# Over-full experts change places with the last four of 64, and the row sums of the expert steps get other PSUM banks

## The diff under test

- Chunks are now right-aligned in the four places of the chunk step. An expert whose first chunk stands in place h changes places with expert 60+h in the order of the pairs, if its number is 6 to 59; `table[96:160]` holds the resulting order, and the loads of pairs 3 to 31 take their experts from it. Pairs 0 to 2 keep theirs.
- The chunk step uses the weights that pairs 30 and 31 left in the four buffers. Where a place of the chunk step wants another expert than the buffer holds, `load_again` fetches gate, up and down by an indirect load; otherwise its index is out of bounds and nothing is fetched. Twelve such loads are always issued. The three ordinary experts' loads for the chunk step and the one indirect are gone.
- DVE computes the swap in `more_chunks`, moves the columns of exchanged experts among the first 18 (`swap_columns`) and places the rows by the new order (`place_rows`).
- The six row sums write `ps_S1`, `ps_P0`, `ps_P1`, `ps_T0`, `ps_T1`, `ps_S1`, and the last six `ps_S1`, `ps_P0`, `ps_P1`, `ps_T0`, `ps_T1`, `ps_V0`, with other waits to match; the down products no longer wait for the adds.

```diff
@@ -1009,18 +1016,23 @@
             for n in range(2 * EARLY + 3, FIXED):
                 gather(n, n % 2)
 
-            def load_fourth(to, matrix, signal):
-
-                pool.indirect_dma_start(to, None, matrix, bass.IndirectOffsetOnAxis(ap=idx[:, 2:3], axis=0),
+            def load_again(h, part, matrix, signal):
+
+                pool.indirect_dma_start(ew[h][:, part * 2048:(part + 1) * 2048], None, matrix,
+                                        bass.IndirectOffsetOnAxis(ap=idx[:, 2 + h:3 + h], axis=0),
                                         bounds_check=E * P - 1, oob_is_err=False).then_inc(signal, 16)
 
             pool.wait_ge(flag_ready, 2)
-            pool.wait_ge(gate_done, PAIRS)
-            load_fourth(ew[3][:, 0:2048], a["w_e_gate"][0].rearrange("e (p k) f -> (e p) (k f)", p=P), fourth_loaded["gate"])
-            pool.wait_ge(up_done, PAIRS)
-            load_fourth(ew[3][:, 2048:4096], a["w_e_up"][0].rearrange("e (p k) f -> (e p) (k f)", p=P), fourth_loaded["up"])
-            pool.wait_ge(down_done, 2 * PAIRS)
-            load_fourth(ew[3][:, 4096:6144], a["w_e_down"][0].rearrange("e (p m) n -> (e p) (m n)", p=P), fourth_loaded["down"])
+            for two in range(2):
+                pool.wait_ge(gate_done, PAIRS - 1 + two)
+                for h in (2 * two, 2 * two + 1):
+                    load_again(h, 0, a["w_e_gate"][0].rearrange("e (p k) f -> (e p) (k f)", p=P), again_loaded["gate"])
+                pool.wait_ge(up_done, PAIRS - 1 + two)
+                for h in (2 * two, 2 * two + 1):
+                    load_again(h, 1, a["w_e_up"][0].rearrange("e (p k) f -> (e p) (k f)", p=P), again_loaded["up"])
+                pool.wait_ge(down_done, 2 * (PAIRS - 1 + two))
+                for h in (2 * two, 2 * two + 1):
+                    load_again(h, 2, a["w_e_down"][0].rearrange("e (p m) n -> (e p) (m n)", p=P), again_loaded["down"])
             pool.wait_ge(xg_loaded[0], 16 * (FIXED // 2 + 1))
             pool.wait_ge(xg_loaded[1], 16 * (FIXED // 2))
             with if_more(pool):
...
-                if j == 0:
-                    load_pair(PAIRS, 0, e[0:2])
-                    load_pair(PAIRS + 1, 1, e[2:3])
-                    return
                 sp.wait_ge(gate_done, PAIRS + j)
                 for h in range(4):
                     sp.dma_start(ew_gate[h], w_eg[bass.ds(e[h], 1)].rearrange("e (p k) f -> p (e k) f", p=P)).then_inc(gate_loaded[h // 2], 16)
@@ -875,11 +882,11 @@
             sp.wait_ge(done["P"], done_at("P", "sh", 3))
             sp.dma_start(tokens, a["consts"][:, NCST:NCST + T]).then_inc(tokens_loaded, 16)
 
-            with sp.Fori(1, PAIRS // 2) as i:
-                for q in range(2):
-                    load_pair(i * 2 + q, q, [(i * 2 + q) * 2, (i * 2 + q) * 2 + 1])
+            for n in range(2, FIRST_MOVED // 2):
+                load_pair(n, n % 2, [2 * n, 2 * n + 1])
             sp.wait_ge(flag_ready, 1)
-            load_chunks(0)
+            for n in range(FIRST_MOVED // 2, PAIRS):
+                load_pair(n, n % 2, [sp.value_load(table[0:1, at:at + 1], min_val=0, max_val=E - 1) for at in (96 + 2 * n, 97 + 2 * n)])
             with if_more(sp):
                 for j in range(1, MORE // 4):
                     load_chunks(j)
...
@@ -698,8 +709,8 @@
             return [(h * CHUNK_CAP, CHUNK_CAP, h) for h in range(4)] if quad else [(h * CAP, CAP, 2 * q + h) for h in range(2)]
 
         LAST_SUMS = [0, 2, 4, 1, 3, 5]
-        last_tiles = [ps["V"][0], ps["S"][1], ps["P"][0]]
-        tiles = [ps["V"][0], ps["V"][1], ps["S"][1]]
+        tiles = [ps["S"][1], ps["P"][0], ps["P"][1], ps["T"][0], ps["T"][1], ps["S"][1]]
+        last_tiles = [ps["S"][1], ps["P"][0], ps["P"][1], ps["T"][0], ps["T"][1], ps["V"][0]]
         scaled = [R_A[:, j * D:(j + 1) * D] for j in range(TT)]
         squares = R_A[:, 6144:6144 + D]
         row_sum, neg_mean, square_sum = rt[:, 2, 0:6], rt[:, 2, 8:8 + TT], rt[:, 2, 16:16 + TT]
...
@@ -1197,12 +1209,14 @@
                 elif k == 1:
                     pe.wait_ge(chunks_ready, 1)
                     mm(ps["S"][1][0:E, 0:1], cc("strict")[0:E, 0:E], chunks[0:E, :], start=True, stop=True)
-                    mm(ps["S"][1][:, P:P + E], cc("ones")[0:E, 0:P], chunks_of[0:E, :], start=True, stop=True).then_inc(chunks_done, 1)
+                    mm(ps["S"][1][:, P:P + E], cc("ones")[0:E, 0:P], chunks_of[0:E, :], start=True, stop=True)
+                    mm(ps["S"][1][:, P + E:P + E + 1], cc("ones")[0:E, 0:P], chunks[0:E, :], start=True, stop=True).then_inc(chunks_done, 1)
                 else:
                     pe.wait_ge(begun_ready, 1)
                     mm(ps["S"][1][0:1, P:P + MORE], cc("tok")[0:E, 0:1], is_in[0:E, :], start=True, stop=True)
                     mm(ps["S"][1][0:1, P + MORE:P + MORE + 1], cc("ones")[0:E, 0:1], chunks[0:E, :], start=True, stop=True)
-                    mm(ps["S"][1][:, 256:258], cc("ones")[0:E, 0:P], fourth[0:E, :], start=True, stop=True).then_inc(chunks_done, 1)
+                    mm(ps["S"][1][:, 256:264], cc("ones")[0:E, 0:P], in_quad[0:E, :], start=True, stop=True)
+                    mm(ps["S"][1][:, 320:320 + E], cc("ones")[0:E, 0:P], place_of[0:E, :], start=True, stop=True).then_inc(chunks_done, 1)
 
             def out_products(st, k0, k1):
...
@@ -1409,6 +1423,7 @@
             def turn(n, q, count):
 
                 pe.wait_ge(xg_loaded[q], 16 * count)
+                pe.wait_ge(added, 6 * n)
                 if not isinstance(n, int):
                     pe.wait_ge(xgT_ready, 2 * n)
                 xv = xg[q].rearrange("c (d k) -> c k d", k=KD)
@@ -1428,14 +1443,15 @@
                                   start=False, stop=(m == 1))
                 return last
 
-            def step(n, q, loaded, quad=False, turned=None, listed=False, lists=LISTED, sums=True, fourth=False):
+            def step(n, q, loaded, quad=False, turned=None, listed=False, lists=LISTED, sums=True, again=False):
 
                 pe.wait_ge(xgT_ready, 2 * n + 2)
+                pe.wait_ge(added, 6 * n + 3)
                 for sems, w, bank, finished, m in ((gate_loaded, ew_gate, ps["P"][0], gate_done, "gate"), (up_loaded2, ew_up, ps["P"][1], up_done, "up")):
                     for c, at in loaded:
                         pe.wait_ge(sems[c], at)
-                    if fourth:
-                        pe.wait_ge(fourth_loaded[m], 16)
+                    if again:
+                        pe.wait_ge(again_loaded[m], 64)
                     for k in range(KD):
                         for r, wide, h in strips(q, quad):
                             last = mm(bank[r:r + wide, 0:256], xgT[q][:, k, r:r + wide], w[h][:, k, :], start=(k == 0), stop=(k == KD - 1))
@@ -1450,10 +1466,13 @@
                 if sums:
                     pe.wait_ge(pieces_ready, 2 * n + 2)
                     pe.wait_ge(back_ready, n + 1)
+                    pe.wait_ge(added, 6 * n + 6)
                     for k in range(6):
-                        if k >= 2:
-                            pe.wait_ge(added, 6 * n + 4 + k)
-                        sum_pieces(tiles[k % 3], back[1 - q], k, isinstance(n, int) and LATER_DOWN.get(n) == k).then_inc(summed, 1)
+                        if k in (3, 4) and turned is not None:
+                            pe.wait_ge(xgT_ready, 2 * n + k)
+                        if k == 5:
+                            pe.wait_ge(added, 6 * n + 7)
+                        sum_pieces(tiles[k], back[1 - q], k, isinstance(n, int) and LATER_DOWN.get(n) == k).then_inc(summed, 1)
                 else:
                     pe.sem_inc(summed, 6)
                 pe.wait_ge(hidT_ready, n + 1)
@@ -1461,10 +1480,9 @@
                     slot_tokens(n + 3, 1 - q)
                 for c, at in loaded:
                     pe.wait_ge(down_loaded[c], at)
-                if fourth:
-                    pe.wait_ge(fourth_loaded["down"], 16)
+                if again:
+                    pe.wait_ge(again_loaded["down"], 64)
                 for half in range(2):
-                    pe.wait_ge(added, 6 * n + 10 + half)
                     for m in range(2):
                         for r, wide, h in strips(q, quad):
                             last = mm(ps["V"][half][r:r + wide, :], hidT[:, m, r:r + wide],
@@ -1485,27 +1503,26 @@
             for n in range(2 * EARLY, PAIRS):
                 step(n, n % 2, [(n % 2, 32 * (n // 2 + 1))], turned=(n + 1) // 2 + 1)
             chunks_n = chunk_count(pe)
-            step(PAIRS, 0, [(0, 32 * (PAIRS // 2 + 1)), (1, 32 * (PAIRS // 2) + 16)], quad=True, fourth=True)
-
-            def last_sums(n):
+            step(PAIRS, 0, [(0, 32 * (PAIRS // 2)), (1, 32 * (PAIRS // 2))], quad=True, again=True)
+
+            def last_sums(n, turned):
 
                 pe.wait_ge(back_ready, n + 1)
                 pe.wait_ge(added, 6 * n + 6)
+                pe.wait_ge(xgT_ready, turned)
                 for m, k in enumerate(LAST_SUMS):
```

(90 more changed lines are left out.)

## The program it belongs to

```python
def moe_ffn(x, w_router, router_bias, w_e_gate, w_e_up, w_e_down, w_s_gate, w_s_up, w_s_down):
    b, s, d = x.shape
    t = x.reshape(-1, d)
    scores = jax.nn.sigmoid((t @ w_router).astype(jnp.float32))
    sel = scores + router_bias.astype(jnp.float32)
...
    _, e_idx = lax.top_k(jnp.where(e_mask, sel, -jnp.inf), TOP_K)
    w = jnp.take_along_axis(scores, e_idx, axis=1)
    w = w / jnp.sum(w, axis=-1, keepdims=True) * ROUTED_SCALE
    gate = jnp.sum(jax.nn.one_hot(e_idx, N_EXPERTS, dtype=jnp.float32) * w[..., None], axis=1)
...
    def expert_step(acc, ew):
        wg, wu, wd, g_col = ew
        hid = jax.nn.silu(t @ wg) * (t @ wu)
        return acc + g_col[:, None] * (hid @ wd), None

    routed, _ = lax.scan(expert_step, jnp.zeros_like(t), (w_e_gate, w_e_up, w_e_down, gate.T))
    shared = (jax.nn.silu(t @ w_s_gate) * (t @ w_s_up)) @ w_s_down
    return (routed + shared).reshape(b, s, d)

def post_norm_block(h, mixer_out, ln1_g, ln1_b, ln2_g, ln2_b, moe_w):
    x1 = layer_norm(ALPHA * h + mixer_out, ln1_g, ln1_b)
    return layer_norm(ALPHA * x1 + moe_ffn(x1, *moe_w), ln2_g, ln2_b)
```

## Baseline

| what | before |
|---|---|
| median of 3 runs | 1045.03 us (1041.67 to 1045.28) |
| the profiled execution, its own time | 1045.7 us |
| its span in the profile | 1043.9 us |
| granted TensorE clock, mean | 0.985 |
| PE busy | 999.1 us (96%) |
| DVE busy | 546.4 us (52%) |
| DMA moved | 313.64 MB, mean 300 GB/s |
| the chain that ended last, by engine | PE 80%, DMA 11%, DVE 5%, issue 2% |
| loads of w_e_gate, w_e_up, w_e_down | 67 each, of 1,024 KB |

### Profiler output for the unedited kernel

The page is one execution under the profiler, slowest core; times in us unless marked ns, Lnnn a source line. Parts: engine busy times, 40 slices in busy tenths (PEclk is TensorE's granted clock), DMA queues, the critical chain, the costliest instruction groups (busy, mean ns, idle before and its releaser), DMA issues.

```text
span 1043.9 us, 17129 instructions
## 1 busy us (share of the span) xinstructions
PE 999.1 (96%) x6281; PEld 658.9 (63%) x6281; DVE 546.4 (52%) x1396; ACT 181.9 (17%) x365; POOL 118.6 (11%) x145
## 2 busy tenths in 40 slices
PE   9999999999999999999999999999999999999954
PEld 4499569889788755467656555555555555555632
DVE  2445137777677333368665454455455445445327
ACT  1421224444333100010010110110111111010102
POOL 4240000030220000001035300000000000000000
PEclk9999999999999999999999999999999999999988
DMA  9633353654878698571899999999999999999961
GB/s 332 227 108 129 104 178 115 169 164 178 296 236 278 216 335 324 231 226 46 351 375 395 385 420 421 420 422 420 420 420 421 421 420 421 420 420 420 419 251 62
DMA packets 83517, 313.64 MB, mean 300 GB/s; under 512 B 14009, under 2 KB 24849, under 8 KB 57593
## 3 DMA queue, kind: packets, MB, share of 16 engines
q1 hardware_dynamic: 64432, 273.75, 66.8%
q0 software_dynamic: 8896, 19.69, 5.7%
q10 hardware_dynamic: 10128, 19.40, 5.2%
HBM read 307.82 MB, written 13.01 MB: 307 GB/s over the span
## 4 chain that ended last, share of the span: by engine, by line
PE 80%; DMA 11%; DVE 5%; issue 2%; ACT 0%; SPq 0%; DVEq 0%
PE ps_P L1441 19%; PE ps_P L1178 16%; PE ps_V L1470 9%; DMA arena<-w_e_up 8%; PE ps_V L1371 6%; PE ps_P L1060 5%; PE ps_V L1215 4%; PE ps_V L1423 3%; DMA arena<-w_e_gate 2%; PE ps_P L1233 2%; PE ps_T L1053 2%; PE ps_T L1417 2%; PE ps_S L1423 1%; DVE x_sb L2222 1%; PE ps_P L1069 1%
## 5 line engine op out<-in xcount | busy, mean ns | idle before, releaser
L1441 PE MATMUL ps_P<-arena,weight_ring 128*64 128x256 f32 (+1 forms) x1152 | 125.7, 393 | 12.8 <-DMA arena<-w_e_gate 10.5
L1470 PE MATMUL ps_V<-arena,branch_out 128*64 128x512 f32 (+1 forms) x544 | 120.6, 598 | 0.0
L1441 PEld LDWEIGHTS ps_P<-arena,weight_ring 128*64 128x64 f32 (+1 forms) x1152 | 80.4, 138 | 61.9 <-issue 24.4
L1441 PE MATMUL ps_P<-arena,branch_out 128*64 128x256 f32 x1024 | 113.9, 379 | 1.7 <-DMA arena<-w_e_up 1.7
L2195 DVE TENSOR_TENSOR branch_out<-branch_out,ps_P 128x256 f32<-128x256 f32 x33 | 13.9, 422 | 191.4 <-PE ps_P L1441 191.4
L1678 ACT ACTIVATE row_piece<-ps_V,merge 128x512 fp32r<-128x512 f32 x66 | 45.4, 687 | 369.2 <-PE ps_V L1470 369.2
L1441 PEld LDWEIGHTS ps_P<-arena,branch_out 128*64 128x64 f32 x1024 | 74.6, 137 | 45.1 <-issue 9.0
L2222 DVE TENSOR_TENSOR x_sb<-x_sb,ps_V 128x512 f32<-128x512 f32 x126 | 80.6, 680 | 2.7 <-PE ps_V L1427 2.7
L2188 DVE SCALAR_TENSOR_TENSOR rest_piece<-ps_V,merge,row_piece 128x512 fp32r<-128x512 f32 x66 | 49.6, 751 | 61.1 <-ACT row_piece L1678 60.9
L1178 PE MATMUL ps_P<-xT,weight_ring 128*128 128x192 f32 x432 | 79.7, 329 | 0.8 <-ACT arena L1590 0.8
L1470 PEld LDWEIGHTS ps_V<-arena,branch_out 128*64 128x64 f32 (+1 forms) x544 | 35.8, 135 | 65.8 <-issue 50.1
(11 more groups left out here) (379 smaller groups left out, 1367.7 us busy)
## 6 DMA issues: line engine op xcount, KB each, us to landing
arena<-w_e_gate SPq DMA_DIRECT2D x67, 1024.0 KB, 14.7
arena<-w_e_up SPq DMA_DIRECT2D x67, 1024.0 KB, 17.7
arena<-w_e_down SPq DMA_DIRECT2D x67, 1024.0 KB, 15.0
weight_ring<-w_in SPq DMA_DIRECT2D x12, 1024.0 KB, 9.6
weight_ring<-w_in ACTq DMA_DIRECT2D x8, 1024.0 KB, 8.4
gates<-arena ACTq DMA_DIRECT2D x12, 384.0 KB, 4.5
arena<-fox_k_t SPq DMA_DIRECT2D x8, 512.0 KB, 3.9
arena<-cache_fox_v SPq DMA_DIRECT2D x8, 512.0 KB, 5.3
```

Source lines behind the costliest of these rows:

```text
L1441: last = mm(bank[r:r + wide, 0:256], xgT[q][:, k, r:r + wide], w[h][:, k, :], start=(k == 0), stop=(k == KD - 1))
L1470: last = mm(ps["V"][half][r:r + wide, :], hidT[:, m, r:r + wide], ew_down[h][:, m, half * 512:(half + 1) * 512], start=(m == 0), stop=(m = ...
```

## Measured

The kernel now needs 1.3% less time.

The changed kernel takes 1031.25 us, median of 4 runs (1028.97 to 1031.88), where the kernel before has 1045.15 us (1041.67 to 1045.65) beside it: ratio 0.9867, 95% interval 0.9842 to 0.9893, that is 13.9 us less.

What follows compares the result with a forecast made beforehand. The prediction took the expert weights' DMA to set the pace from 620 us on. Its sum was 1045.0 - 10.4 (standstill) - 2.0 (row sums) + 3.4 (later start) - 3.0 (early pairs) = 1033.0; it said 1034 us, range 1029 to 1040.

Steps and rivals of the forecast that it cites:

- PE's standstill for the over-full experts' weights: Before the chunk step: PE's wait from 999.3 to 1009.7 us goes, with nine loads of 1,024 KB; 10.4 us less.
- The row sums: In each expert step: sums no longer wait for DVE's adds, about 1.0 us a step; 2.0 us off the tail.
- In the paced steps that buys nothing: In the 30 DMA-paced steps the faster row sums save no time.
- from 620 us on: Experts' stage from 620 us: the weights' DMA sets the pace, share 1.02 at 421 GB/s.
- The later start: Before pair 0: DVE's second chunk piece grows from seven operations to sixteen; pair 0 starts about 3.4 us later.
- The swap of columns and the placing of rows: Before pair 0's hidden product: some 4 us of DVE work fit into its 4.78 us of idle.
- The twelve indirect loads: Loads for the chunk step: they end before their use, skipped ones needing some 7 us to land.
- The give-back of 3 us in the early pairs: Early pairs, DMA share 0.98 and below: they run faster by their sums and give back about 3 us.
- The strongest way to slower: No over-full expert can change places; 9.4 MB are loaded a step later, time 1051 us; chance of slower 0.04.

Runs made afterwards that it cites:

- the second trace: The changed kernel itself run again, nothing altered, beside the kernel before: median 1031.58 us against 1041.93 us, ratio 0.9903 (0.9879 to 0.9927).

## Afterwards

### Why the prediction was right, and which of its terms were not

The forecast was 1034 us (1029 to 1040), faster; measured were 1031.25 us, 1.3% less than before with an interval well clear of none. The direction, the place and the largest term were right. Among the smaller terms one was left out (1.9 us), one hardly came (0.2 us in place of 3.0), and two were too large; that they offset each other but for 1 us is luck, and 2.7 us of the measured 13.9 most likely have nothing to do with the change. Pair 0 is the first of the 32 pairs, and the chunk step comes after the last.

**The main cause.** The gain is the end of the experts' stage. In the kernel before, PE stood still from 999.3 to 1009.7 us, since the weights of the three over-full experts (9.4 MB, 22 us of DMA at 420 GB/s) queued behind all the pairs' weights. In the changed kernel the chunk step finds its weights in the buffers and starts as the last pair ends. From the end of the last pair's up products to the end of the kernel it is 53.24 us before and 39.56 us after: 13.7 us. With the exchange of experts alone and the old banks the kernel was 7.9 us faster (ratio 0.9924), with the new banks alone it can't be told from the kernel before (0.9986, interval 0.9964 to 1.0009). With no expert allowed to move, so that the same megabytes are fetched after all, it kept 4.4 us only.

**PE's standstill for the over-full experts' weights, forecast 10.4 us: right.** It measured 10.5 us, all of it gone.

**A term left out: the clock behind the standstill, 1.9 us.** The chunk step's gate and up products took 9.00 us before and 7.11 us after, the same 128 products. In the kernel before, the granted clock over them was 0.79 on average, so they ran in part at 1.2 instead of 2.4 GHz, after 10.4 us without a product in which it had already been 0.69 on average; in the changed kernel it is 1.00. The kernel before (length, busy of PE, PEld, DVE, ACT, POOL, clock, DMA share, GB/s):

```profile
1009.70:1018.80 9.10, 9.00 (x128) 4.97 (x128) 0.00 (x0) 0.38 (x1) 0.00 (x0) 0.79 0.09 38
```

The trace agrees with the Trainium skill, "TensorE: Matmul & The Clock Gate", section "What's actually happening", by which an idle array is run at the lower clock. The wait's own length was in the forecast, the slower restart behind it was not, though the trace of the kernel before showed a clock of 0.69 over the standstill.

**The row sums, forecast 1.0 us a step, 2.0 us at the end: right in kind, 1.3 us in size.** A pair that waits for nothing took 15.37 us before and takes 14.57 us now, so the banks are worth 0.80 us. From the first row sum to the first down product the last pair went from 3.75 to 2.93 us, 0.82 us, and the chunk step from 3.37 to 2.92 us, 0.45 us. The 1.0 us had been read from the idle times of the weight loads before the sums, which is more than the products lost, and with three gaps of 0.30 us where that step has two.

**"In the paced steps that buys nothing": right, though "from 620 us on" was not.** The time of a pair, from one silu to the next, shows two paces in either kernel. Before (the first two lines one pair apart, then the last two):

```profile
705.89 0.39 ACT L1672 ACTIVATE branch_out<-ps_P 128x256 f32<-128x256 f32 x1 [2.77 <-PE ps_P L1441]
721.26 0.39 ACT L1672 ACTIVATE branch_out<-ps_P 128x256 f32<-128x256 f32 x1 [2.77 <-PE ps_P L1441]
...
971.14 0.38 ACT L1672 ACTIVATE branch_out<-ps_P 128x256 f32<-128x256 f32 x1 [2.77 <-PE ps_P L1441]
987.31 0.38 ACT L1672 ACTIVATE branch_out<-ps_P 128x256 f32<-128x256 f32 x1 [2.76 <-PE ps_P L1441]
```

After:

```profile
714.28 0.39 ACT L1689 ACTIVATE branch_out<-ps_P 128x256 f32<-128x256 f32 x1 [2.77 <-PE ps_P L1457]
728.84 0.39 ACT L1689 ACTIVATE branch_out<-ps_P 128x256 f32<-128x256 f32 x1 [2.77 <-PE ps_P L1457]
...
937.53 0.38 ACT L1689 ACTIVATE branch_out<-ps_P 128x256 f32<-128x256 f32 x1 [2.78 <-PE ps_P L1457]
953.73 0.38 ACT L1689 ACTIVATE branch_out<-ps_P 128x256 f32<-128x256 f32 x1 [2.80 <-PE ps_P L1457]
```

15.37 us turn into 16.17 before, at the 26th pair (about 890 us); 14.57 turn into 16.20 after, at the 17th (about 745 us). The slower pace is DMA's: a pair needs 6.29 MB of weights and 0.52 MB of gathered rows, 6.82 MB, and at 421 GB/s that is 16.2 us. DMA is thus behind PE in every pair, but first the weights that lie ready are used up, 0.8 us a pair before and 1.6 us after. What is used up is about the same, 19 pairs of 0.8 us before and 10 pairs of 1.6 us after, some 15 to 16 us. The faster PE only gets there sooner, and both kernels end the last pair's up products after nearly the same time from pair 0's first product, 498.13 and 497.89 us. With half of the down weights' bytes left out, all pairs from the seventh on ran at 14.57 us and the kernel took 1007.93 us, 23 us less: so much of the changed kernel's time is PE waiting for bytes. PE's waits for up weights, 3.4 us before, are 21.3 us after.

The Trainium skill, "DMA: Bandwidth & Descriptors", section "Where 436 GB/s comes from", puts the ceiling of the core's 16 ports at 435 GB/s. The 420 to 421 GB/s of this stage lie 3% below it, and so far the trace agrees; the same section's limit of about 358 GB/s for loads from HBM is exceeded here, where one core runs alone. DMA thus runs near its rate, and fewer bytes or bytes moved earlier are what is left.

**The later start, forecast 3.4 us: 2.9 us to pair 0's first product, and more behind it.** From the shared expert's last activation to that product it was 10.48 us before and 13.34 us after. The seven DVE operations that PE waits for have become some sixteen, and the wait went from 1.45 to 2.77 us; the other 1.5 us are the further small products (about 0.6 us) and the turning of the first rows, which took 1.97 us instead of 1.16, at a granted clock of 0.54 over these products instead of 0.81.

**The swap of columns and the placing of rows, forecast to fit into 4.78 us of DVE's idle time: 0.8 us did not fit.** DVE's new work there is 4.0 us, as forecast. But from 491.15 us on DVE ran without a pause, and it took up pair 0's hidden values 1.24 us after their last product had ended, not 0.46 us as before, so PE waited 0.62 us (0.35 us in the second trace). The idle time had been read where pair 0's gate and up products took 9.90 us, at a clock of 0.71; in the changed kernel they took 8.46 us, at 0.84, and left DVE less room. The twelve indirect loads did end before their use: no product waits for one.

**The give-back of 3 us in the early pairs: 0.2 us were left of it.** This is the step that failed. It took the DMA share of 0.98 and below in the early pairs for room in which faster row sums bring the end nearer. The second to sixth pair did run 2.85 us faster together (85.49 to 82.64 us), as forecast. But pair 0 lost 1.0 us (20.28 to 21.31 us from its first gate product to pair 1's silu): its down products began 0.7 us earlier after that first product (12.46 us instead of 13.13), but ran for 5.35 instead of 3.65 us at a granted clock of 0.67. Why the clock was low there stays open. The loads that wait for these products went out later, pair 2's down weights at 510.50 us instead of 509.35 us, and later on the bytes set the pace. Until 620 us DMA had moved no more than before (the kernel before):

```profile
500.00:520.00 20.00, 18.98 (x139) 12.04 (x136) 12.83 (x30) 1.76 (x3) 0.99 (x1) 1.00 0.99 396
520.00:540.00 20.00, 19.77 (x126) 12.34 (x124) 13.68 (x34) 1.76 (x3) 5.31 (x6) 1.00 0.99 402
540.00:560.00 20.00, 19.77 (x125) 11.31 (x127) 11.77 (x37) 2.22 (x4) 8.80 (x10) 1.00 0.95 366
...
580.00:620.00 40.00, 39.33 (x280) 24.02 (x276) 19.99 (x46) 3.90 (x7) 7.70 (x9) 1.00 1.00 405
```

With the 560 to 580 us rows of either kernel (388 and 389 GB/s) the sum from 500 to 620 us is 47.2 MB before and 47.1 MB after: in the changed kernel DMA was busy for 0.94 and 0.95 of the time from 500 to 540 us instead of 0.99, which cost what the later windows brought. Between pair 0's first product and the last pair's up products the gain was 0.2 us, not 3.0. What the new banks alone brought in this stretch was 0.9 us without the exchange (498.13 to 497.27 us) and 1.7 us with it (499.59 to 497.89 us), and the slower down products of pair 0 took most of that back. With the start of the changed kernel put off by another 3.6 us, they ran for 3.65 us and the stretch took 496.45 us, 1.4 us less; the other 2.1 to 2.5 us of the delay reached the end of the trace.

**The sum by the traces.** 10.5 (standstill) + 1.9 (clock) + 1.3 (sums in the last two steps) + 0.2 (between) - 2.9 (start) gives 11.0 us; the traces have 11.1 from the shared expert's last activation on. The other 2.7 us of the 13.9 lie ahead of that activation, where neither kernel differs but for 55 columns fewer of constants. A second set of runs, with the activation again 3.9 us ahead of that first trace of before, gave 10.1 us (ratio 0.9903, 0.9879 to 0.9927), and the eight traces of all the kernels have that activation between 477.5 and 484.8 us, with no order by kernel. So the change is worth about 11 us, and the forecast of 12.0 us as a sum was nearer to that than to the first measured 13.9.

**The strongest way to slower did not come, and would not have been slower.** The over-full experts are 12, 45 and 49, and all could move. With none allowed to, the kernel took 1038.54 us beside 1042.0 us before, where the forecast had 1051 us, 6 us more than before: the fetches go out from 968 us on into buffers that come free one after the other, and run beside the last pair, at the price of four waits of 6.1 us in all.

### What to carry to other kernels

Where loads run for long at the full rate, compare bytes per step over rate with the engine's own pace: if the first is longer, and the stage lasts until the loads that lie ready are used up, the end is set by the bytes, and a faster engine only reaches its waits sooner. Work that comes after the last load should use what is already in the buffers. Here 9.4 MB at the end of the queue cost 10.5 us of standstill and 1.9 us of clock, and still 5.0 us where they were fetched beside the last pair. A delay in front of the first loads of such a stage was not given back by a faster engine behind it. And idle time read at a low clock of one engine shrinks when that clock rises, so a fit into it should leave room.

### What the runs showed of the hardware

- A DMA share near 1 does not mean that anything waits. With half-rows of the down weights (pieces of 2 KB) the share was 0.99 to 1.00 at 387 to 389 GB/s with PE busy for all of 700 to 900 us; with whole rows it was 1.01 to 1.02 at 420 to 421 GB/s, both while PE waited (changed kernel, 740 to 960 us: busy for 200.85 of 220 us) and while it did not (620 to 700 us). The Trainium skill, "Perfetto Trace Analysis", section "Identifying the Most-Contended Engine", calls occupancy misleading for the 16 DMA engines, and the trace agrees.
- The clock made 1.7 us of difference in the same sixteen products: pair 0's down products took 5.35 us in both traces of the changed kernel and in the one with the old banks, and 3.65 us in those with the start put off or with no expert exchanged. What decides which stays open.
- An indirect load with all its rows out of bounds still takes about 1 us of POOL to issue and, in the median, 2.9 to 5.8 us to land; twelve of them lay off the path here.
